# Attention jobs of a hybrid decoder layer: key groups alternated, value products split over two output halves

## The diff under test

A sparse or sliding job (g, i) now holds heads 2g and 2g+1 of both key groups, in the order group 0, group 1, group 0, group 1. So neighbouring score products read different halves of the partitions. The transposes place the four heads by key group in the PSUM bank (0, 2, 1, 3). The value product of a key block becomes two: 64 stationary columns of key group 0 with the first 256 moving columns into partitions 0 to 63, and those of key group 1 with the other 256 into partitions 64 to 127. The output copy moves 128 x 256 in place of 64 x 512. Sinks, slopes and gates are picked in the new head order. Differential jobs stay as they are.

```diff
@@ -422,13 +425,20 @@
                 r, hd = j % 2, 2 * g + j // 2
                 rows = slice(DH * r, DH * r + DH)
                 return qc[rows, hd, tq], kd[rows, hd, 0:n]
-            rows = slice(DH * g, DH * g + DH)
-            q = (qb if kind == "swa" else qa)[rows, j, tq]
+            kv, head = j % 2, 2 * g + j // 2
+            rows = slice(DH * kv, DH * kv + DH)
+            q = (qb if kind == "swa" else qa)[rows, head, tq]
             k = {"slc": ks, "win": kw, "swa": kb, "cmp": kcmp}[kind]
             return q, k[rows, lo * P:lo * P + n]
 
         def slope_of(kind, g, j):
-            return 2.0 ** (-2.0 * (2 * g + j // 2 + 1)) if kind == "dif" else 2.0 ** -(4 * g + j + 1)
+            if kind == "dif":
+                return 2.0 ** (-2.0 * (2 * g + j // 2 + 1))
+            return 2.0 ** -(4 * (j % 2) + 2 * g + j // 2 + 1)
+
+        def by_head(t, g):
+
+            return t.rearrange("p (k j) -> p j k", k=2)[:, 2 * g:2 * g + 2, :]
 
         def distances(kind, i, n):
             if kind == "cmp":
@@ -846,13 +856,12 @@
                 if CLOSES[s] and part:
                     kind, g, i = JOBS[s]
                     act.wait_ge(pv_done, TURN0[s + 1])
-                    rows = slice(DH * g, DH * g + DH)
                     if kind == "dif":
                         act.activation(odn[:, i, 256 * g:256 * g + 256], bank[6][:, 0:256], ACT.Copy).then_inc(o_out, 1)
                     else:
                         dst = ob if kind == "swa" else oa
-                        act.activation(dst[rows, :, i * P:(i + 1) * P],
-                                       bank[6][rows, :].rearrange("p (j t) -> p j t", j=4),
+                        act.activation(dst[:, 2 * g:2 * g + 2, i * P:(i + 1) * P],
+                                       bank[6][:, 0:2 * P].rearrange("p (j t) -> p j t", j=2),
                                        ACT.Copy).then_inc(o_out, 1)
 
             for s in range(NJ + 1):
@@ -1090,7 +1099,8 @@
                 if kind == "cmp":
                     dve.memset(rows[:, :, NBLK:P], 0.0)
                 if kind == "swa":
-                    dve.tensor_copy(rows[:, :, n:n + 1], sinks[:, 4 * g:4 * g + 4].unsqueeze(2))
+                    dve.tensor_copy(rows[:, :, n:n + 1].rearrange("p (j k) n -> p j (k n)", k=2),
+                                    by_head(sinks, g))
                 for j in range(4):
                     dve.wait_ge(scored, 4 * s + j + 1)
                     last = dve.scalar_tensor_tensor(rows[:, j, 0:n], distances(kind, i, n),
@@ -1118,8 +1128,9 @@
                 link(dve.reciprocal(f, e))
                 if kind in ("slc", "win", "cmp"):
                     br = ("cmp", "slc", "win").index(kind)
-                    gates = ga[:, i, 12 * g + br:12 * g + br + 10:3]
-                    link(dve.tensor_tensor(f, f, gates, ALU.mult))
+                    gates = by_head(ga[:, i, br:24:3], g)
+                    pairs = f.rearrange("p (j k) -> p j k", k=2)
+                    link(dve.tensor_tensor(pairs, pairs, gates, ALU.mult))
                 if kind == "dif":
                     link(dve.tensor_tensor(f, f, lamv, ALU.mult))
                     for hh in range(2):
@@ -1640,27 +1651,28 @@
                         pe.wait_ge(turned_out, n - 1)
                     for q in range(nb if kind == "dif" else 4):
                         if kind == "dif":
-                            src = S[:, 4 * (s % 2) + 2 * a, q * P:(q + 1) * P]
+                            src, to = S[:, 4 * (s % 2) + 2 * a, q * P:(q + 1) * P], q
                         else:
-                            src = S[:, 4 * (s % 2) + q, a * P:(a + 1) * P]
-                        last = pe.transpose(bank[4 + n % 2][:, q * P:(q + 1) * P], src, ident)
+                            src, to = S[:, 4 * (s % 2) + q, a * P:(a + 1) * P], 2 * (q % 2) + q // 2
+                        last = pe.transpose(bank[4 + n % 2][:, to * P:(to + 1) * P], src, ident)
                     last.then_inc(turned, 1)
 
                 def values(n, a):
                     pe.wait_ge(turned_out, n + 1)
                     if first_of_out and a == 0 and OUT0[s] >= 1:
                         pe.wait_ge(o_out, OUT0[s])
-                    rows = slice(DH * g, DH * g + DH)
                     if kind == "dif":
                         hd = 2 * g + a
                         for q in range(nb):
                             last = mm(bank[6][:, P * a:P * a + P], PT[:, n % 4, q * P:(q + 1) * P],
                                       vd[:, q, P * hd:P * hd + P], start=(q == 0), stop=(q == nb - 1))
                     else:
-                        v = {"slc": lambda: vs[:, a, rows], "win": lambda: vw[:, a, rows],
-                             "swa": lambda: vb[:, lo + a, rows], "cmp": lambda: vcmp[:, rows]}[kind]()
-                        last = mm(bank[6][rows, :], v, PT[:, n % 4, :], start=first_of_out and a == 0,
-                                  stop=CLOSES[s] and a == turns - 1)
+                        v = {"slc": lambda: vs[:, a, :], "win": lambda: vw[:, a, :],
+                             "swa": lambda: vb[:, lo + a, :], "cmp": lambda: vcmp[:, :]}[kind]()
+                        for kv in range(2):
+                            rows = slice(DH * kv, DH * kv + DH)
+                            last = mm(bank[6][rows, 0:2 * P], v[:, rows], PT[:, n % 4, 2 * P * kv:2 * P * kv + 2 * P],
+                                      start=first_of_out and a == 0, stop=CLOSES[s] and a == turns - 1)
                     last.then_inc(pv_done, 1)
 
                 turns = turns_of(kind, i)
```

## The computation

```python
NSA_HEADS, NSA_KV, SWA_HEADS, SWA_KV, HEAD_DIM, Q_BLOCK = 8, 2, 8, 2, 64, 128
...
    qb = q.reshape(B, nq, Q_BLOCK, HKV, G, dh)
    s = jnp.einsum('bnqkgd,bnckd->bnkgqc', qb, kband).astype(jnp.float32) * (dh ** -0.5)
...
    s = s - slopes_kg[None, None, :, :, None, None] * dist.astype(jnp.float32)[None, :, None, None, :, :]
    s = jnp.where(mask[None, :, None, None, :, :], s, NEG)
...
        p = jax.nn.softmax(jnp.concatenate([s, sk], axis=-1), axis=-1)[..., :-1]
    o = jnp.einsum('bnkgqc,bnckd->bnqkgd', p.astype(v.dtype), vband)
...
    o = g[..., 0:1] * o_c.reshape(B, S, H, dh) + g[..., 1:2] * o_s + g[..., 2:3] * o_w
...
        merged = (g[:, :, 0] * (o_a @ w_branch_a[i]) + g[:, :, 1] * (o_b @ w_branch_b[i])
                  + g[:, :, 2] * (o_c @ w_branch_c[i]))
```

## Baseline

| what | before |
|---|---|
| median of 3 runs | 1543.66 us (1536.31 to 1549.49) |
| span of the profiled execution | 1549.0 us |
| TensorE (PE) busy | 1467.5 us, 95% |
| TensorE weight loads (PEld) busy | 1005.5 us, 65% |
| VectorE (DVE) busy | 897.7 us, 58% |
| ScalarE (ACT) busy | 686.5 us, 44% |
| 16 DMA engines | 327.12 MB, mean 211 GB/s |

### One profiled run, no edit

One profiled execution on the slowest core, in us unless ns is written; L12 is line 12 of the kernel. 1 busy time (PEld: TensorE's weight loads), 2 busy tenths in 40 slices (PEclk: granted clock), 3 DMA queues, 4 the chain that ended last, 5 costly groups with the idle time before them and its releaser, 6 DMA issues. The chain is left out here.

```text
span 1549.0 us, 18545 instructions
## 1 busy us (share of the span) xinstructions
PE 1467.5 (95%) x6328; PEld 1005.5 (65%) x6328; DVE 897.7 (58%) x1670; ACT 686.5 (44%) x1040; POOL 319.6 (21%) x200
## 2 busy tenths in 40 slices
PE   7999999999999799999999999999999999999955
PEld 6587767656767557774446777767666766676622
DVE  3123445544546458545867666676666766666528
ACT  3234444444456634021014566655665556556400
POOL 1000000000000000000012444444344443443253
PEclk9999999999999999979999999999999999999978
DMA  9411121212220454461316999999999999999466
GB/s 311 133 55 55 55 79 31 69 49 81 83 75 28 100 172 172 148 241 45 149 56 244 363 365 363 357 359 357 360 357 350 360 359 345 349 350 354 164 236 268
DMA packets 103982, 327.12 MB, mean 211 GB/s; under 512 B 15792, under 2 KB 55280, under 8 KB 79344
## 3 DMA queue, kind: packets, MB, share of 16 engines
q1 hardware_dynamic: 79568, 269.37, 48.9%
q0 software_dynamic: 22848, 56.66, 10.1%
q10 hardware_dynamic: 1504, 0.30, 0.1%
HBM read 313.69 MB, written 37.75 MB: 227 GB/s over the span
## 5 line engine op out<-in xcount | busy, mean ns | idle before, releaser
L1290 DVE TENSOR_TENSOR halves<-floats,halves 128x4096 fp32r<-128x4096 f32 x64 | 283.2, 4425 | 152.4 <-ACT halves L942 152.4
L686 POOL DMA_INDIRECT y_rows<-floats,small x64 | 203.2, 3175 | 376.0 <-ACT floats L976 356.7
L1917 PE MATMUL bank<-floats,floats 128*128 128x512 f32 x512 | 233.3, 598 | 6.6 <-DMA floats<-in_exp_w_down_dram 2.3
L1893 PE MATMUL bank<-halves,halves 128*128 128x512 f32 x512 | 231.8, 453 | 3.1 <-DVE halves L1392 1.7
L942 ACT ACTIVATE halves<-floats 128x4096 fp32r<-128x4096 f32 x64 | 231.7, 3621 | 0.0
L1556 PE MATMUL bank<-halves,halves 128*128 128x512 f32 (+3 forms) x552 | 206.9, 375 | 3.6 <-DVE halves L1049 1.4
L1558 PE MATMUL bank<-halves,halves 128*128 128x512 f32 (+3 forms) x552 | 202.1, 366 | 0.0
L1895 PE MATMUL bank<-halves,halves 128*128 128x512 f32 x512 | 201.9, 394 | 0.0
L1557 PE MATMUL bank<-halves,halves 128*128 128x512 f32 (+3 forms) x552 | 201.8, 366 | 0.0
L1894 PE MATMUL bank<-halves,halves 128*128 128x512 f32 x512 | 199.6, 390 | 0.0
L1917 PEld LDWEIGHTS bank<-floats,floats 128*128 128x128 f32 x512 | 92.2, 190 | 103.5 <-issue 97.6
(11 more groups left out here) (253 smaller groups left out, 2014.0 us busy)
## 6 DMA issues: line engine op xcount, KB each, us to landing
floats<-in_exp_w_gate_dram SPq DMA_DIRECT2D x64, 1024.0 KB, 7.8
floats<-in_exp_w_up_dram SPq DMA_DIRECT2D x64, 1024.0 KB, 16.0
floats<-in_exp_w_down_dram SPq DMA_DIRECT2D x64, 1024.0 KB, 16.4
floats<-in_w_in_dram SPq DMA_DIRECT2D x24, 1024.0 KB, 5.5
floats<-in_nsa_w_k_dram SPq DMA_DIRECT2D x4, 1024.0 KB, 13.5
floats<-in_nsa_w_v_dram SPq DMA_DIRECT2D x4, 1024.0 KB, 10.3
gate_rows<-floats POOLq DMA_DIRECT2D x16, 256.0 KB, 3.6
floats<-gate_rows SPq DMA_DIRECT2D x4, 1024.0 KB, 24.1
```

Of the source, the lines that this page charges most:

```text
L686: pool.indirect_dma_start(y_dram, bass.IndirectOffsetOnAxis(ap=idyr[0:CAP, r:r + 1], axis=0), y[0:CAP, r % 2, :], None, bounds_check=last_ ...
L1290: dve.tensor_tensor(gu_lower(r), gu_raw(r), gu_upper(r), ALU.subtract).then_inc(e_lower, 1)
L1893: mm(dst, xgh[:, r % 2, k, :], wh[:, :, k, :], start=(k == 0), stop=False)
L1917: last = mm(bank[5 + half][:, :], hT[:, r % 2, k, :], dn[:, k, 512 * half:512 * half + 512], start=(k == 0), stop=(k == NF - 1))
```

## Forecast, written ahead of the run

The prediction took TensorE to bound the attention stage and summed -26 us of scores, -18 of values and +6 of returned waits to -38 us, giving 1506 us with a range of 1488 to 1528.

## On the chip

New time over old: 0.973, so faster.

| what | before | after |
|---|---|---|
| median | 1546.58 us (4 runs, 1536.31 to 1554.6) | 1503.31 us (4 runs, 1502.42 to 1505.98) |
| ratio, with its 95% interval | | 0.973 (0.9684 to 0.9776) |
| span of the profiled execution | 1549.0 us | 1502.2 us |
| TensorE busy | 1467.5 us | 1417.0 us |
| VectorE, ScalarE busy | 897.7, 686.5 us | 891.2, 681.0 us |

What follows compares the result with a forecast made beforehand.

Steps and rivals of the forecast that it cites:

- TensorE bounds the stage: Attention stage: TensorE, busy 403.46 of 409 us, sets the pace; shortening its work shortens the span until the bias-exponential-scaling chain shows.
- The scores save 26 us, priced by the differential jobs: Sparse and sliding score products: alternating partition halves saves 26 of 71.48 us, at 0.25 against 0.46 us a 512-column record.
- The values save about 18 us: Value products: 62 of 1.0 us each save 0.25 to 0.4 us apiece through partly overlapping output halves, about 18 us.
- The forecast's doubt: Value products: no output overlap, +12 us, shorter scores only uncover waits; about 1545 us (chance of within 1%: 0.08).
- 6 us come back as waits: Attention jobs: the VectorE and ScalarE chain has less time to hide in, giving back an estimated 6 us.
- the forecast's first case: Attention jobs: waits arise above all for long jobs that follow a compressed one; part of the 6 us.
- The forecast's second case: Within a job: the second copy of probabilities has a shorter product ahead of it; part of the 6 us.
- The wait for the first branch weights: At the first branch weights: the 7.42 us wait hangs on the last projection, not the jobs, and stays.

## Review

### Why the prediction was right

The sum closes: the attention stage takes 382.55 us in place of 429.86. The main cause of the outcome is that two matmuls of half the array now run side by side, in two places: score products that read different partition halves, and value products that write different output halves. TensorE's busy time in the stage fell by 50.9 us, and TensorE sets the pace there.

- **TensorE bounds the stage.** Right. It was busy 415.90 of 429.86 us, and of the 50.9 us taken from it 47.3 arrived in the stage's length.
- **The scores save 26 us, priced by the differential jobs.** Right: the score products of the sparse and sliding jobs went from 61.4 to 34.7 us, 26.7 saved. The differential jobs, which already used both input halves, gave the price to within the rounding of the rows: 8.0 us for 32 records at 64x512, 4.0 for their 16. With the alternation alone the kernel took 1512.52 us (ratio 0.9813, 0.9744 to 0.9882).
- **The values save about 18 us.** The mechanism was right and the size was off: 62.62 to 38.2 us, 24.4 saved. That is 0.39 us of each of the 62 products, at the upper end of the 0.25 to 0.4 that was allowed; the sum used 0.29. The step that was mis-sized is the overlap of the four records of a key block: only the second record of one product was to meet the first of the other, so that three slots of four would remain. The trace shows both records of both products in pairs. Where one block of 128 keys stands alone, its records start at 281.697, 281.703, 281.963 and 281.970 us, and the scores behind them at 282.28, so the block holds TensorE for 0.58 us. Four such records on one output half cost 62.9 us / 62 = 1.01 us, of which three quarters would be 0.76 us and half 0.51. With the split alone the kernel took 1516.5 us (ratio 0.9808, 0.9754 to 0.9861), and the value line the same 38.2 us.
- **The forecast's doubt, that output halves don't overlap at all.** It would have kept the values at 62.62 us or above, and the forecast charged 12 us more for two extra records and a load per product. With both products of a key block on one output half the values cost 62.9 us and the kernel took 1539.48 us, of which 17.1 us are products of zeros that this variant needs to open each output. So the doubt fell, since two halves overlap, and its 12 us were too high: the split itself cost 0.3 us.
- **6 us come back as waits, as the job's chain on VectorE and ScalarE has less time to hide in.** Right in kind, and near in size: TensorE's idle time in the stage grew by 3.6 us. The value products wait 5.1 us for a ScalarE copy where they had waited 1.1, in four places. Two of them, 3.0 us together, are the forecast's first case: a compressed job's copy behind the exponentials of the long job that follows it. The other two, 2.1 us, are a long job's first copy behind the exponentials of the next long job. The forecast's second case, a later copy within a long job, is there and small: eight gaps of 0.10 us. The wait for the first branch weights stayed, at 6.22 us for 7.42. The four longer waits come from the shorter scores: they are there with the alternation alone (5.3 us) and hardly with the split alone (1.4 us). The eight short gaps come from the split: they are there with it alone and not with the alternation alone.

So the forecast sum of -38 us (1506) was short by 6.4 us of the values, 0.7 of the scores and 2.4 of waits, against 47.3 us in the stage of the two profiled executions and 43.3 us by the medians (1546.58 to 1503.31). That the total came within 3 us of the forecast is in part luck. The stage gained 9.3 us more than forecast. The forecast started from a median of 1543.66 us, which a fourth run moved up to 1546.58. And the stretches behind attention were 2.9 us longer in the profiled execution after, none of which the forecast is about.

The overlap is also stated by the Trainium skill, "TensorE: Matmul & The Clock Gate", "Part 3: Packing small matmuls — row/col tiling": products on different row groups or different column groups of the array run concurrently, with measured gains of 3.07 for four row tiles and 2.38 for three column tiles. The traces agree in kind: two row halves gave 61.4 / 34.7 = 1.77 and two column halves 62.62 / 38.2 = 1.64.

### What to carry to other kernels

Where heads or groups fill only half of the contraction rows or half of the output columns, issue work of both halves close together: here that was worth 26.7 us on 61.4 and 24.4 us on 62.6, with no arithmetic saved and even twice as many value products. A neighbour in the same trace that already does it is the best price list. Then look for what the shorter engine time uncovers: ScalarE's fixed order of exponentials before a copy gave 4 to 5 us back.

### What the runs showed of the hardware

- The order within a job didn't matter for TensorE. With the heads on input halves 0, 0, 1, 1 in place of 0, 1, 0, 1 the 32 records at 64x512 cost the same 8.0 us. If only neighbours on different halves overlapped, seven slots of eight would have been left, an estimate of 7/8 of 14.8 us, 13 us. The trace of that variant shows a product of the other half starting 0.014 us after the first one, ahead of the second product in program order. The semaphore that reports finished products rose 1.14, 2.00, 2.04 and 2.08 us after the first start (1.14, 1.18, 2.00 and 2.04 when alternating), so it fits completion reported in program order. VectorE saw its second score product later for it (four biases in 2.67 us in place of 2.48).
- The Trainium skill, "TensorE: Matmul & The Clock Gate", Part 3, "The mechanism", says of matmuls "strict FIFO, no reordering", in start and end. The 0.014 us and the 8.0 us don't fit that for the start across input halves, and the measurement decides. For the end, the order in which the products were reported fits it.
- A value product between neighbours of 128 stationary columns costs 0.09 us less when it has 128 stationary columns itself than when it has 64. The product alone costs about the same (61.9 and 62.6 us for 62 of 512 moving columns). But from the start of the last projection record to the start of the values it is 0.23 us with 128 columns and 0.32 us with 64. Over most of 44 entries and 12 exits to transposes that is an estimate of 4.5 to 5 us. It is most of what the alternation with an unsplit, 128-column value product saved beyond its scores: 32.3 us of busy time in the stage, where the scores explain 26.7. The Trainium skill, "TensorEngine Tiling (Array Packing)", "Key Properties", says that changing the tiling mode drains TensorE; the 0.09 us agree with that in sign.
- The branch and routing stretch behind attention took 267.5 to 279.6 us in six executions on the same work, with mean granted clocks of 0.98 to 0.94. The three long ones each had one stretch of 20.5 us at a granted clock of 0.50 in it, the three short ones none. The 12 us between them are over a quarter of the whole gain, so variants that lie this close are compared by the attention stage and not by their totals. The profiled executions before and after both had such a stretch, so their difference of 46.8 us doesn't come from it.
